# Slots of a mixture-of-experts tile: an expert's tokens in rank order, or dealt over every fourth partition

**Profiler page.** The page is one execution under the profiler, slowest core; times in us unless marked ns, Lnnn a source line. Parts: engine busy times, 40 slices in busy tenths (PEclk is TensorE's granted clock), DMA queues, the critical chain, the costliest instruction groups (busy, mean ns, idle before and its releaser), DMA issues.

```text
span 799.6 us, 13073 instructions
## 1 busy us (share of the span) xinstructions
PE 739.9 (93%) x4340; PEld 539.2 (67%) x4340; DVE 495.4 (62%) x1217; ACT 273.1 (34%) x653; POOL 248.7 (31%) x301
## 2 busy tenths in 40 slices
PE   5999999999999999999999999976997979897795
PEld 2958586877768585866565553546886767676683
DVE  1679889797978798896745774653443434343343
ACT  1453553635454544535432321211221212121121
POOL 0243342423433433422000331003543434343422
PEclk9999999999999999999999999986999999899898
DMA  9900303030111822031597886113998979798832
GB/s 309 357 28 1 108 1 108 1 108 0 69 38 37 227 87 56 0 109 61 189 307 252 298 257 248 55 56 105 294 309 280 287 255 283 248 290 255 248 80 38
DMA packets 58876, 126.72 MB, mean 158 GB/s; under 512 B 15940, under 2 KB 28260, under 8 KB 58684
## 3 DMA queue, kind: packets, MB, share of 16 engines
q1 hardware_dynamic: 47284, 99.92, 37.1%
q0 software_dynamic: 9216, 17.85, 9.6%
q10 hardware_dynamic: 2336, 8.46, 2.7%
HBM read 109.86 MB, written 33.16 MB: 179 GB/s over the span
## 4 chain that ended last, share of the span: by engine, by line
PE 39%; DMA 16%; issue 15%; DVE 15%; POOL 5%; DVEq 4%; POOLq 3%; ACT 2%; SPq 1%; ACTq 0%
DMA w_arena<-in_w_down 15%; PE bank L1778 10%; PE bank L2104 9%; DVE cv L1074 6%; PE bank L2110 4%; PE bank L1760 3%; PE bank L1720 3%; PE bank L1711 3%; POOL rstd L1530 2%; POOLq L1573 2%; POOLq L1529 1%; DVEq L931 1%; DVEq L1072 1%; PE bank L1802 1%; POOL cv L1574 1%
## 5 line engine op out<-in xcount | busy, mean ns | idle before, releaser
L2104 PEld LDWEIGHTS bank<-w_arena 128*128 128x128 f32 x992 | 127.2, 210 | 45.3 <-issue 37.0
L2104 PE MATMUL bank<-w_arena 128*128 128x128 f32 x992 | 129.8, 294 | 26.0 <-DMA w_arena<-in_w_down 25.0
L1778 PE MATMUL bank<-w_out_sb,mix_back 128*128 128x512 f32 x256 | 116.8, 600 | 0.0
L1468 DVE TENSOR_TENSOR w_arena<-w_arena,bank 128x128 f32<-128x128 f32 x32 | 9.2, 288 | 136.9 <-ACT w_arena L866 136.9
L1778 PEld LDWEIGHTS bank<-w_out_sb,mix_back 128*128 128x128 f32 x256 | 46.3, 190 | 50.3 <-issue 50.1
L1720 PE MATMUL bank<-w_arena,tT 128*128 128x512 f32 (+1 forms) x192 | 73.4, 537 | 1.4 <-DMA w_arena<-in_w_in 1.4
L1720 PE MATMUL bank<-w_arena,xT 128*128 128x512 f32 (+1 forms) x192 | 71.6, 526 | 0.0
L1074 DVE SCALAR_TENSOR_TENSOR cv<-raw,par,cv 128x128 f32<-128x128 f32 x192 | 68.9, 420 | 2.4
L2110 PE MATMUL bank<-w_arena 128*128 128x512 f32 x124 | 60.4, 610 | 0.7 <-DVE w_arena L1468 0.7
L1528 POOL TENSOR_TENSOR stat<-stat,eps 128x1 f32<-128x1 f32 (+4 forms) x35 | 9.6, 275 | 162.4 <-ACT junk L671 89.4
L1760 PEld LDWEIGHTS bank<-xT,w_arena 128*128 128x128 f32 x512 | 58.4, 192 | 0.5
(11 more groups left out here) (316 smaller groups left out, 1221.8 us busy)
## 6 DMA issues: line engine op xcount, KB each, us to landing
w_arena<-in_w_gate SPq DMA_DIRECT2D x31, 512.0 KB, 5.3
w_arena<-in_w_up SPq DMA_DIRECT2D x31, 512.0 KB, 9.3
w_arena<-in_w_down SPq DMA_DIRECT2D x31, 512.0 KB, 22.4
x<-in_x_prompt SPq DMA_DIRECT2D x16, 512.0 KB, 5.5
w_arena<-in_w_in SPq DMA_DIRECT2D x3, 2048.0 KB, 14.1
mix_back<-in_x_prompt_by_channel SPq DMA_DIRECT2D x8, 512.0 KB, 3.9
cum_rows<-cum_dram SPq DMA_DIRECT2D x8, 512.0 KB, 4.5
mix_dram<-mix SPq DMA_DIRECT2D x8, 512.0 KB, 5.3
```

What stands on the lines that cost most here:

```text
L1778: ins = pe.matmul(bank[out_bank(i, c)][:, :], mix_back[tile % 2][:, k, :], w_out[:, k, 512 * c:512 * c + 512], start=k == 0, stop=k == KC - 1)
L2104: ins = pe.matmul(out[:, a * P:(a + 1) * P], gu[:, a, k, :], xgT[w % 2][:, k, :], start=k == 0, stop=k == KC - 1)
```

**Timings so far.**

| what | before |
|---|---|
| times of three runs | 800.38, 801.75, 803.02 us; median 801.75 us |
| span of the profiled execution, its own time | 799.6 us |
| TensorE matmul busy | 739.9 us (93%) |
| mean granted TensorE clock | 0.968 |
| DMA moved | 126.72 MB, mean 158 GB/s |
| indirect DMA (the software queue) | 9216 packets, 17.85 MB |

**Task.**

```python
gate = g_top * (e_top / jnp.sum(e_top, axis=-1, keepdims=True))
expert = g_idx * EXP_PER_GROUP + e_idx
combine = jnp.einsum('tk,tke->te', gate, jax.nn.one_hot(expert, N_EXPERTS, dtype=jnp.float32))
hid = jax.nn.silu(jnp.einsum('td,edf->tef', t, w_gate)) * jnp.einsum('td,edf->tef', t, w_up)
hid = hid * combine[:, :, None].astype(hid.dtype)
y = jnp.einsum('tef,efd->td', hid, w_down)
```

**Patch.** The slot of rank r becomes (r mod 30)*4 + r div 30, for r from 0 to 119; the decode slots stay. The kernel compares ranks with a constant row, as before, and only the numbers in that row change: a new row C_DEAL holds for each slot the rank that belongs there. The old row keeps its first 32 columns for its other uses, so that the constants grow by 32 columns. Both places that make one-hot rows of ranks use the new row: the experts' tables and those of the overflow tiles.

```diff
--- before.py
+++ after.py
@@ -63,10 +63,12 @@
 CREDIT = 2
 
 
-C_ID, C_TRI, C_STRICT, C_ONES, C_BAND, C_IOTA, C_CHOICE = 0, 128, 256, 384, 512, 768, 896
+C_ID, C_TRI, C_STRICT, C_ONES, C_BAND, C_IOTA, C_CHOICE = 0, 128, 256, 384, 512, 768, 768 + NE
 C_SLOT = C_CHOICE + 2 * (TILES + 1)
 C_RANK = C_SLOT + 1
-C_END = C_SLOT + 3
+C_DEAL = C_SLOT + 3
+C_END = C_DEAL + P
+RUNS = ROWS // 4
 
 
 W_DT = V_END
@@ -110,13 +112,15 @@
     c[:, C_ONES:C_ONES + P] = 1.0
     c[:, C_BAND:C_BAND + P] = np.where(q > r, 0.0, -BIG)
     c[:, C_BAND + P:C_BAND + 2 * P] = np.where(q <= r, 0.0, -BIG)
-    c[:, C_IOTA:C_IOTA + ROWS] = np.arange(ROWS)
-    c[:, C_IOTA + ROWS:C_IOTA + P] = 2 * SEQ + np.arange(DEC)
+    c[:, C_IOTA:C_IOTA + NE] = np.arange(NE)
     i = np.arange(2 * TILES)
     c[:, C_CHOICE:C_CHOICE + 2 * TILES] = i // 2 * P + r - EMPTY
     c[0:ROWS, C_SLOT] = EMPTY
     c[ROWS:P, C_SLOT] = SEQ + np.arange(DEC)
     c[:, C_RANK:C_RANK + 2] = 2 * SEQ + r
+    slot = np.arange(ROWS)
+    c[:, C_DEAL:C_DEAL + ROWS] = slot % 4 * RUNS + slot // 4
+    c[:, C_DEAL + ROWS:C_DEAL + P] = 2 * SEQ + np.arange(DEC)
     return c
 
 
@@ -1264,7 +1268,7 @@
             def dve_select(pairs, sel):
                 n = pairs.stop - pairs.start
                 dve.drain()
-                dve.tensor_tensor(sel, con[:, C_IOTA:C_IOTA + P].unsqueeze(1).to_broadcast([P, n, P]),
+                dve.tensor_tensor(sel, con[:, C_DEAL:C_DEAL + P].unsqueeze(1).to_broadcast([P, n, P]),
                                   flat_rank[:, pairs].unsqueeze(2).to_broadcast([P, n, P]), ALU.is_equal).then_inc(T["part"], 1)
 
             def dve_choices(pairs, sel, rhs):
@@ -1512,7 +1516,7 @@
                 dve.drain()
                 dve.tensor_tensor(over_chosen, over_chosen, quo[:, 3, :].unsqueeze(2).to_broadcast([P, PAIRS, OVER_TILES]), ALU.mult)
                 for a in range(3):
-                    dve.tensor_tensor(over_sel[a], con[:, C_IOTA:C_IOTA + P].unsqueeze(1).to_broadcast([P, THIRD, P]),
+                    dve.tensor_tensor(over_sel[a], con[:, C_DEAL:C_DEAL + P].unsqueeze(1).to_broadcast([P, THIRD, P]),
                                       quo[:, 1, a * THIRD:(a + 1) * THIRD].unsqueeze(2).to_broadcast([P, THIRD, P]), ALU.is_equal).then_inc(T["over"], 1)
                 dve.wait_ge(T["over"], 4)
                 dve.tensor_scalar(slot_tab[:, NE:NE + OVER_TILES], bank[1][:, 0:OVER_TILES], float(EMPTY), None, ALU.add)
```

**Forecast.** The prediction took the expert stage to be paced by TensorE, with waits for weight loads and a lower clock behind them. Taking off 18 us of waits and some 2 us of clock gave 802 - 20 = 782 us, range 773 to 802.

**Effect.** Run time went down by 5.0%.

The changed kernel takes 761.31 us (761.18 to 762.63, four runs) against 801.07 us (800.05 to 803.02) for the kernel before: a ratio of 0.9495, 95% interval 0.9473 to 0.9517. The profiled execution spans 759.5 us against 799.6 us, with the same 13,073 instructions.

What follows compares the result with a forecast made beforehand.

Steps and rivals of the forecast that it cites:

- The cause: Expert stage: half-empty tiles filled from partition 0 load only some DMA engines; dealing rows over blocks of four levels them.
- One sign: Expert stage, 691 to 694 us: DMA share 0.40 while TensorE waited, read as few engines still working through rows.
- The waits: Expert matmuls waiting for weight loads: 18 of 31.9 us go, with evenly filled engines at about 315 GB/s.
- The matmuls behind the waits: Expert stage: the clock falls to its lower level behind waits (0.57 from 686 to 691 us); some 2 us gained.
- the forecast's two terms: Expert stage: 18 us fewer waits for weights and some 2 us by the clock, 20 us together.
- The rival: Indirect transfers: engines take rows in turn by index, so waits grow by half, 818 us; chance of slower 0.12.

**Why the prediction was wrong, though it named the cause.**

**The cause held.** The prediction said that gathered and scattered rows load only some of the 16 DMA engines, since half-empty tiles are filled from partition 0, and that dealing them over blocks of four levels the load. That is the main cause of the 40 us. With ranks still dealt at stride four, but partitions 0 to 63 filled first, the kernel took 794.6 us; with consecutive ranks, in blocks of four taken by turns from the lower and the upper half, 767.1 us; with three rows in the lower half for one in the upper, 781.8 us. So the time follows, in the main, how evenly the two halves are filled, and neither the stride nor the order of the ranks. Each of an expert's three weight loads reports its landing by 16 single signals, 48 in all. For one expert, with partitions 0 to 63 filled first, 24 of them came within 2.8 us of the first, the 25th after 9.3 us and the last after 18.5 us; with the change all 48 for the same expert came within 7.1 us.

One sign that the prediction gave for this was misread. It took the DMA share of 0.40 from 691 to 694 us of the kernel before as a stretch in which TensorE waited, but TensorE ran matmuls for 2.68 of these 3 us. What holds is that the load for the next expert had not landed until 693.8 us, while the share was so low.

**The waits: 18 us forecast, 25.1 us measured.** The prediction took 265 GB/s at a DMA share of 0.84 and divided, for about 315 GB/s with all engines full; with that, TensorE's pace would "nearly be met", so only 18 of 31.9 us of waits were written off. This step failed. The changed kernel moved 338 to 348 GB/s in these stretches, at a share of 1.02 to 1.03, and TensorE's pace was met in full: its idle time in the experts' stretch went from 25.1 to 0.02 us. A row with even loads in the trace of before, 383 GB/s at a share of 1.06 from 8 to 30 us, was the better bound for engines evenly filled, and it was not used. The starting figure was off as well: the 31.9 us of waits for weights were taken at the matmuls and at TensorE's weight loads together (25.0 and 6.9 us), while the matmuls' own idle time was 25.1 us. The two parts (us, times, longest):

```profile
PE bank L2104 <- DMA w_arena<-in_w_down: 25.0, 13, 4.2
...
PEld bank L2104 <- DMA w_arena<-in_w_down: 6.9, 4, 3.4
```

**The matmuls behind the waits: 2 us forecast, 14.1 us measured, some 11 us of it the clock.** This is the larger miss. The prediction saw 5 us at 0.57 of the clock behind a wait of the kernel before, with TensorE busy throughout. That row alone is worth some 2 us (5.00 us at 0.57 are 2.85 us at the full clock), yet 2 us is what it allowed for the whole stage. In the experts' stretch the same matmuls took 210.2 us before and 196.1 us after, and the mean granted clock rose from 0.94 to 0.99. Around one wait of the kernel before it looked like this (stretch, us, busy time of each engine, granted clock, DMA share, GB/s):

```profile
679.00:684.00 5.00, 1.93 (x6) 0.62 (x4) 2.67 (x3) 1.28 (x2) 1.25 (x4) 0.95 0.79 230
684.00:691.00 7.00, 6.74 (x35) 6.77 (x36) 0.00 (x0) 0.02 (x1) 1.83 (x2) 0.55 0.84 251
```

TensorE ran matmuls for 1.93 of 5 us, and for the next 7 us the clock stood mostly at the lower of its two levels (1.2 instead of 2.4 GHz), though TensorE was busy for 6.74 of them. At 0.55 of the clock these 6.74 us are worth about 3.7 us at the full one: some 3 us lost here alone, more than the prediction allowed for the whole stage. The kernel before has five stretches at the lower level behind its first expert, one in or right behind each of the five loads through which its chain runs:

```profile
605.00:608.40 3.40, 3.40 (x16) 3.40 (x17) 0.00 (x0) 0.00 (x0) 2.21 (x2) 0.51 1.00 370
646.00:649.40 3.40, 3.40 (x18) 3.40 (x17) 0.00 (x0) 0.00 (x0) 0.36 (x1) 0.51 0.80 246
683.50:690.30 6.80, 6.04 (x28) 6.07 (x29) 0.00 (x0) 0.00 (x0) 2.33 (x2) 0.50 0.89 271
724.50:727.90 3.40, 3.40 (x19) 3.40 (x17) 0.00 (x0) 0.00 (x0) 1.05 (x1) 0.51 0.87 313
755.20:762.00 6.80, 6.09 (x29) 6.12 (x30) 0.00 (x0) 0.00 (x0) 1.21 (x2) 0.50 0.48 139
```

TensorE was busy for 22.3 us in these five, worth about 11 us at the full clock, so that some 11 us were lost; the changed kernel has none of them, its clock is 1.00 from 553.9 to 745.5 us. The other 3 us were lost at the full clock, where the 32 gate and up matmuls took 3.81 us right behind a wait (at 654.1 us) and 3.57 us without one (at 660.6 us), and 13 such waits at 0.24 us each are an estimated 3.1 us.

**The sum.** 25.1 us of waits, 14.1 us of slower matmuls and 1.2 us at the end, less 0.3 us at the start, are 40.1 us: 799.6 to 759.5 us. With the forecast's two terms at their measured sizes it would have been 802 - 39 = 763 us.

**The rival** of the prediction, engines that take rows in turn by their index, so that slots four apart would make it slower (818 us), is out: the change is faster. What no earlier row showed, the runs now do: the partition of a row decides the time. The Trainium skill ("DMA: Bandwidth & Descriptors", The descriptor swizzle) gives, for one 128-partition transfer, the engine as 8 * (partition >> 6) + ((partition >> 2) & 7), so that partitions 0 to 63 fall to eight engines and 32 to 35 share the engine of 0 to 3. The runs agree for indirect transfers: 794.6 us with the lower half filled first, and 767.1 us with 0 to 31 and 64 to 95 filled by 64 rows, where engines of eight neighbouring partitions, half of them idle, should have left it near the 802 us of before.

**Left open.** Whether the loaded half was held up in the engines' own queues or at the ports of the memory behind them was not tried apart; the placing of the rows changes both. Nor was it tried whether the gathers or the scatters weigh more, since a row stays in its partition from one to the other. What parts the 761 us of the change from the 767 us of blocks by turns, and the 795 us of the lower half first from the 802 us of before, was not tried either.

**What to carry to other kernels.**

Partly filled tiles that are gathered or scattered by row should spread their rows over all partition blocks, by permuting the slots: in this kernel a constant row did it at no cost in instructions. Look for it where a load lands late (22 us here) although the mean DMA share is below 1 (0.84): that mean can hide full engines beside idle ones, and the times of a load's single completion signals show it. Where a wait that goes away sits on TensorE, price the matmuls behind the wait too, by the granted clock of those stretches, over all waits and not one: here they gave 14.1 us, some 11 us of it by the clock, beside 25.1 us of idle time.

**What the runs showed of the hardware that was not expected.**

An indirect DMA over 128 partitions loads the engines by the partition of the rows it moves: with the rows in partitions 0 to 63 first, 24 of the 48 completion signals of one expert's weight loads came within 2.8 us and the others between 9.3 and 18.5 us. With the rows level, the core moved 51.22 MB in 150 us (570 to 720 us), 341 GB/s, beside an unbroken stream of matmuls at the full clock. And what the clock costs at such stalls varied. In its profiled execution the kernel with the lower half filled first had nearly the matmul idle time of before, but only three stretches of 3.4 us at the lower clock behind its first expert (from 611.8, 652.7 and 697.1 us), where the kernel before had five, 23.8 us in all. The first group is the kernel before's, the second that kernel's (busy us, mean ns, then the idle time and what ended it):

```profile
L2104 PE MATMUL bank<-w_arena 128*128 128x128 f32 x992 | 129.8, 294 | 26.0 <-DMA w_arena<-in_w_down 25.0
```

```profile
L2110 PE MATMUL bank<-w_arena 128*128 128x128 f32 x992 | 123.4, 285 | 24.5 <-DMA w_arena<-in_w_down 23.5
```

The idle time differs by 1.5 us, the time of the same 992 matmuls by 6.4 us; in the changed kernel they take 118.0 us. Why the clock fell less often is not shown. Nor is the clock shown to be all of the 8 us between the two kernels: in other executions, at the same mean granted clock of 0.971, the lower half first took 794.28 and 797.35 us, and the kernel before 801.52 and 803.99 us.
